# Unread TensorE products in the waits of the norms and of two attentions

### Which function is being tuned?

```python
def reference(...):
    x = first_block(x, norm_g, w_in, ..., w_o, final_norm_g)      # h = rms_norm(x); proj = h @ w_in; ...; rms_norm(x)
    return second_block(x, c_2, ...)

def second_block(x, ...):
    ...
    for i in range(DEPTH_2):
        mod = c_act @ ada_w[i] + ada_b[i]
        sh1, sc1, g1, sh2, sc2, g2 = [m[:, None, :] for m in jnp.split(mod, 6, axis=-1)]
        h = _rmsnorm(x, norm1_g[i]) * (1.0 + sc1) + sh1
        ...                                        # i = 0: top-k attention, i = 1: short convolution
        x = x + g1 * y
        h = _rmsnorm(x, norm2_g[i]) * (1.0 + sc2) + sh2
        x = x + g2 * _swiglu(h, ffn_w_gate[i], ffn_w_up[i], ffn_w_down[i])
    return x
```

### What does the change do?

`busy(n, tile)` issues n products of 512 columns into bank 7, whose results nobody reads, from a weight tile that is already split, or, with no tile, from columns that GpSimd sets to 1.0 at the start. `norm_stat` calls it with 5, 4 and 5 products; the norm in front of attention two, which is written out, with 5, 6 and 3; 30 stand at the very start. Eight more stand in front of the first scores of attention one, and `busy_heads(4)`, products of 256 columns, in front of the value products of eight steps of attention two.

```diff
@@ -318,6 +318,7 @@
         var_done, root_done, rinv_done = sem("var_done"), sem("root_done"), sem("rinv_done")
         stat_mm, t1_done, h_hi_done, h_lo_done = sem("stat_mm"), sem("t1_done"), sem("h_hi_done"), sem("h_lo_done")
         x_final = sem("x_final")
+        ones_done = sem("ones_done")
         u_done, gate_mm, gate_out = sem("u_done"), sem("gate_mm"), sem("gate_out")
         b2_done, root_b = sem("b2_done"), sem("root_b")
         ta_done, iu_done, states_done = sem("ta_done"), sem("iu_done"), sem("states_done")
@@ -546,13 +547,36 @@
                                       VC[:, at_col + n:at_col + n + 1].to_broadcast([P, P]), cs("ident"))
                 return mm
 
+            def busy(n, tile):
+
+                if tile is None:
+                    pe.wait_ge(ones_done, 1)
+                    w, moving = YA_hi[:, 0:P], YA_hi[:, 0:S]
+                else:
+                    pe.wait_ge(lo_done, tile.n * 2 + 1)
+                    at = 2 * tile.slot % 4 * HALF
+                    w, moving = W_hi[:, at:at + P], W_hi[:, at:at + S]
+                for _ in range(n):
+                    pe.matmul(ps[7][:], w, moving, start=True, stop=True)
+
+            def busy_heads(n):
+
+                pe.wait_ge(lo_done, T_AO2 * 2 + 1)
+                at = 2 * (T_AO2 % 4) % 4 * HALF
+                for _ in range(n):
+                    pe.matmul(ps[4][:, 2 * P:4 * P], W_hi[:, at:at + P], W_hi[:, at:at + 2 * P], start=True, stop=True)
+
             def early_sums(z):
                 return lambda k: square_sums(z, (SS,), False) if k == 5 else None
 
-            def norm_stat(z, need=None):
+            def norm_stat(z, tile, need=None):
+                if tile is not None:
+                    busy(5, tile)
                 square_sums(z, (ch(SQ, 1),), True, need)
+                busy(4, tile)
                 pe.wait_ge(rinv_done, z + 1)
                 stat_rows((z % 2) * 24 + 16, 2).then_inc(stat_mm, 1)
+                busy(5, tile)
 
             def gates(i):
                 j = U_ORDER[i]
@@ -642,9 +666,10 @@
                 mm.then_inc(pv_mm, 1)
 
 
+            busy(30, None)
             pe.wait_ge(consts_in, 16)
             square_sums(0, (SS,), False, (ss_step, 6))
-            norm_stat(0, (ss_step, 7))
+            norm_stat(0, None, (ss_step, 7))
             linear_pair(T_U, 0, 5)
             for t in range(T_U + 2, T_Q):
                 linear(Tile(t), H_hi, H_lo, own=t > 2)
@@ -653,6 +678,8 @@
             for c in range(1, 10):
                 linear(Tile(T_Q + c), H_hi, H_lo)
             values(Tile(T_V))
+            for _ in range(8):
+                pe.matmul(ps[7][:], H_hi[:, 0:P], ch(H_hi, 0), start=True, stop=True)
             pe.wait_ge(rope_done, 10)
             qk(0)
             linear(Tile(T_GA), H_hi, H_lo)
@@ -694,10 +721,13 @@
                 linear(Tile(T_WO + q), MG_hi, MG_lo,
                        first=(lambda k: (a_lo_done, 16 - 8 + k + 1)) if q == 0 else None,
                        between=(lambda k: square_sums(2, (SS, SSG), False) if k == 5 else None) if q == 7 else None)
+            busy(5, Tile(T_QKV2))
             square_sums(2, (ch(SQ, 0), ch(SQ, 1)), True)
+            busy(6, Tile(T_QKV2))
             pe.wait_ge(rinv_done, 3)
             stat_rows(44, 2).then_inc(stat_mm, 1)
             stat_rows(40, 6).then_inc(stat_mm, 2)
+            busy(3, Tile(T_QKV2))
 
 
             def head_columns(squares, at_col, bank):
@@ -849,6 +879,8 @@
                 if s == 17:
                     pe.wait_ge(head_var, 6)
                     pe.wait_ge(rope_done, 10 + 14)
+                if 16 < s <= 24:
+                    busy_heads(4)
                 if s > 16:
                     pv(s - 1)
                 if s == 16:
@@ -866,7 +898,7 @@
             for q in range(8):
                 linear(Tile(T_AO2 + q), YA_hi, YA2_lo, first=(lambda k: (y_lo_done, 32)) if q == 0 else None,
                        between=early_sums(3) if q == 7 else None)
-            norm_stat(3)
+            norm_stat(3, Tile(T_FFN0))
 
             def segment(t0, bodies, hi, lo, chunks=KC, first=None, pair=None, sums=None):
 
@@ -899,11 +931,11 @@
                                 sums=4 if layer == 0 and g == 2 else None)
 
             ffn(T_FFN0, 0, 2, 16)
-            norm_stat(4)
+            norm_stat(4, Tile(T_CONV))
             segment(T_CONV, 4, H_hi, H_lo, pair=3)
             segment(T_CONVB, 2, H_hi, H_lo)
             segment(T_CO, 2, B_hi, B_lo, first=lambda k: (a_lo_done, 16 + 22 + k + 1), sums=5)
-            norm_stat(5)
+            norm_stat(5, Tile(T_FFN1))
             ffn(T_FFN1, 1, 4, 16 + 22 + 8)
 
 
@@ -1349,6 +1381,7 @@
 
         @block.gpsimd
         def _(pool):
+            pool.memset(YA_hi[:, 0:S].bitcast(F32), 1.0).then_inc(ones_done, 1)
             pool.memset(HALF_NEG[:, 0:1], -0.5).then_inc(pool_chain, 1)
             for x in QX1[:2]:
                 pool.memset(x[:, :], 0.0).then_inc(pool_chain, 1)
```

### Where does the old version spend its time?

The page is one execution under the profiler, slowest core; times in us unless marked ns, Lnnn a source line. Parts: engine busy times, 40 slices in busy tenths (PEclk is TensorE's granted clock), DMA queues, the critical chain, the costliest instruction groups (busy, mean ns, idle before and its releaser), DMA issues.

```text
span 1734.7 us, 23016 instructions
## 1 busy us (share of the span) xinstructions
PE 1668.1 (96%) x7756; PEld 1329.5 (77%) x7756; DVE 1015.6 (59%) x2004; ACT 703.0 (41%) x1329; POOL 76.8 (4%) x61
## 2 busy tenths in 40 slices
PE   6999999999999998888999999999999899999999
PEld 5777777778877775467888888887888788888887
DVE  7788876665467797835655563466454533333334
ACT  5364676653343335753333323234223433332322
POOL 0020000000000073100000000000000000000000
PEclk9999999999999998999999999999999999999999
DMA  6453444444331120002455553352333233333333
GB/s 241 158 158 113 146 153 154 156 149 137 97 97 49 49 86 25 1 25 73 170 193 194 193 195 121 121 182 86 97 97 97 73 98 97 97 97 97 97 97 110
DMA packets 56775, 202.82 MB, mean 117 GB/s; under 512 B 6576, under 2 KB 6704, under 8 KB 56560
## 3 DMA queue, kind: packets, MB, share of 16 engines
q1 hardware_dynamic: 56688, 201.68, 35.5%
HBM read 198.38 MB, written 2.10 MB: 116 GB/s over the span
## 4 chain that ended last, share of the span: by engine, by line
PE 88%; DVE 6%; ACT 2%; issue 2%; DMA 1%; SPq 0%; POOL 0%; DVEq 0%; ACTq 0%; POOLq 0%
PE bank L480 25%; PE bank L482 25%; PE bank L481 25%; PE bank L584 2%; PE bank L639 2%; PE bank L618 1%; PE bank L523 1%; PE bank L524 1%; DVE W_lo L1433 1%; PE bank L538 1%; DVE SB L2042 1%; DVE AW L1447 1%; PE bank L725 1%; PE bank L744 1%; PE bank L526 1%
## 5 line engine op out<-in xcount | busy, mean ns | idle before, releaser
L480 PE MATMUL bank<-H_hi,W_hi 128*128 128x512 f32 x1336 | 534.5, 400 | 3.3 <-DVE W_lo L1433 2.2
L481 PE MATMUL bank<-H_lo,W_hi 128*128 128x512 f32 x1336 | 521.7, 390 | 0.0
L482 PE MATMUL bank<-H_hi,W_lo 128*128 128x512 f32 x1336 | 521.6, 390 | 0.0
L1433 DVE TENSOR_TENSOR W_lo<-RAW,W_hi 128x512 fp32r<-128x512 f32 x538 | 351.4, 692 | 180.6 <-ACT W_hi L919 164.4
L919 ACT ACTIVATE W_hi<-RAW 128x512 fp32r<-128x512 f32 x538 | 317.3, 625 | 271.6 <-PE bank L482 235.3
L480 PEld LDWEIGHTS bank<-H_hi,W_hi 128*128 128x128 f32 x1336 | 251.3, 188 | 73.4 <-issue 19.7
L481 PEld LDWEIGHTS bank<-H_lo,W_hi 128*128 128x128 f32 x1336 | 251.6, 188 | 54.4 <-issue 4.5
L482 PEld LDWEIGHTS bank<-H_hi,W_lo 128*128 128x128 f32 x1336 | 251.4, 188 | 53.2
L482 PE MATMUL bank<-A_hi,W_lo 128*128 128x512 f32 x352 | 137.1, 390 | 0.0
L481 PE MATMUL bank<-A_lo,W_hi 128*128 128x512 f32 x352 | 137.1, 390 | 0.0
L480 PE MATMUL bank<-A_hi,W_hi 128*128 128x512 f32 x352 | 137.1, 389 | 0.0
(11 more groups left out here) (263 smaller groups left out, 2007.8 us busy)
## 6 DMA issues: line engine op xcount, KB each, us to landing
RAW<-weights SPq DMA_DIRECT2D x269, 512.0 KB, 3.7
AW<-ada SPq DMA_DIRECT2D x100, 512.0 KB, 3.7
X<-x_t SPq DMA_DIRECT2D x4, 512.0 KB, 5.5
y_t<-X SPq DMA_DIRECT2D x8, 256.0 KB, 2.0
LW<-lru_w SPq DMA_DIRECT2D x1, 1024.0 KB, 12.6
QX<-QR SPq DMA_DIRECT2D x40, 16.0 KB
CROW<-crow SPq DMA_DIRECT2D x1, 512.0 KB, 10.7
ROPE<-rope SPq DMA_DIRECT2D x1, 512.0 KB, 13.4
```

The costliest lines, as they stand in the source:

```text
L480: pe.matmul(dst, wh, ch(hi, k), start=(k == 0), stop=False)
L481: pe.matmul(dst, wh, ch(lo, k), start=False, stop=False)
L482: mm = pe.matmul(dst, wl, ch(hi, k), start=False, stop=(k == chunks - 1))
L1433: dve.tensor_tensor(W_lo[:, w], RAW[:, c:c + HALF], W_hi[:, w], ALU.subtract).then_inc(lo_done, 1)
```

### How long did it take before?

| | |
|---|---|
| median of three runs | 1737.9 us |
| the profiled execution, first to last instruction | 1734.7 us |
| TensorE busy | 1668.1 us (96%) |
| VectorE busy | 1015.6 us (59%) |
| ScalarE busy | 703.0 us (41%) |
| mean granted TensorE clock | 0.985 of full |
| TensorE's share of the chain that ended last | 88% |

### What was expected?

TensorE was taken to bound the kernel almost everywhere. Terms of 1.9 + 7.5 + 2 + 1.5 = 13 us, with 2 us taken off for remaining clock dips, gave 1727 us, between 1721 and 1734 us.

### What happened to the run time?

The kernel now needs 0.68% less time.

The changed kernel takes 1725.3 us (1725.08 to 1728.4) against 1736.9 us of the kernel before beside it (1733.33 to 1741.28): a ratio of 0.9932, 95% interval 0.9919 to 0.9946, or 11.5 us less. The profiled execution spans 1723.5 us (1734.7 before), and its mean granted clock is 0.994 (0.985 before). The clock stands at one of two levels, 1.2 and 2.4 GHz (products of 512 columns start 0.43 or 0.23 us apart), so a mean of 0.985 over 1734.7 us is 0.015 x 2 x 1734.7 = 52 us at half clock, and 0.994 over 1723.5 us is 21 us.

What follows compares the result with a forecast made beforehand.

Steps and rivals of the forecast that it cites:

- some loss: Projections after the norm at 520 us, heavy on VectorE: part of that norm's 2.5 us is lost there, size not given.
- The reading of the clock: Around the norms: the clock falls because TensorE idles and rises once it works densely; fillers of 1.1, 0.9, 1.1 us fit.
- The four later norms: Second block's norms: 1.9 us at the 813 us norm, 2.5 us at each of the other three, slow for eight to eleven products.
- seven slow products at 0.2 us: First projection behind the norm at 813 us: about seven products save 0.2 us each if the clock holds.
- 2 us for places where the clock still dips: Whole kernel: 2 us taken off the 13 us sum for remaining dips of the clock.
- The start: Kernel start: 30 products fit ahead of the constants, which arrive at 11.54 us; about 2 us gained.
- Attention one: Attention one: almost no gain, since VectorE is full there.
- Attention two: Attention two: four half-width products before eight value steps, 0.45 us each in waits of about 0.8 us, may return 1.5 us.
- The rival: Fifteen places: clock falls anyway, fillers run at 0.43 us each, some 0.5 us added per place, 1745 us; slower given 0.04.

### Why the prediction came true, and which of its parts did not

**The main cause.** The kernel became 11.5 us faster (1736.9 to 1725.3 us) because the unread products (fillers) in TensorE's waits keep its clock from falling to half. Those in the waits of the four later norms alone bring 7.9 us (1738.6 to 1730.8 us, ratio 0.9952), those in attention two alone 2.9 us (1737.2 to 1734.3 us, ratio 0.9984). It is the work of the full products that does it: with tiny products, 2 columns instead of 512, in the waits of the norms, and all else of the change kept, 1735.1 us were left against 1738.6 us, and the clock fell in the norms again (0.81 from 1180 to 1190 us, 0.66 from 1370 to 1380 us, where the norms' products alone hold 1.00 in both stretches). In the profiled executions before and after, the time at half clock went from 52 to 21 us, and the span from 1734.7 to 1723.5 us: 0.36 us gained for each us at half clock, less than the half that a TensorE without waits would give. The 0.36 is too high if anything, because the profile of the kernel before gives a clock of 1.00 at the start, where the products come at half speed, and so its 52 us leave that stretch out.

The Trainium skill, in the page "TensorE: Matmul & The Clock Gate", section "Part 1: The HAM clock gate (the "warmup" mystery)", says that the throttled state is the default and that activity releases it. The runs agree in so far as products of full width in the waits kept the clock up. The busy share of the profile is no sign of it: with tiny products in attention two TensorE counted as busy for all of 670 to 680 us, at a clock of 0.52.

**What each part was worth in the traces.** Eight kernels were profiled, one execution each: before, after, and six with some of the parts. Their stretches can be sorted by whether the kernel has the part of the change that lies in the stretch; the tiny products stand by themselves.

| stretch, from the end of the one above unless said | without its products, us | with them, us | with tiny ones, us | gained on average, us | forecast, us |
|---|---|---|---|---|---|
| first norm: its first sum to the projection's last product | 20.2 to 21.1 (3 kernels) | 18.3 to 19.7 (4) | 20.95 | 1.5 | 2 |
| attention one: to its first value products | 149.7 to 152.8 (4) | 151.4 to 153.1 (4) | | -1.6 | almost nothing |
| norm at 520 us: to the projection's last product | 355.4 to 355.7 (2) | 353.3 to 354.9 (5) | 355.7 | 1.5 | 2.5, less some loss |
| attention two: first to last value products | 87.9 to 91.7 (3) | 85.2 to 87.9 (4) | 91.7 | 4.1 | 1.5 |
| norm at 813 us: to the projection's last product | 67.2 to 68.1 (2) | 65.7 (5) | 67.6 | 2.0 | 1.9 |
| norm at 1182 us: the same | 368.1 to 368.5 (2) | 366.3 to 366.4 (5) | 368.4 | 2.0 | 2.5 |
| norm at 1366 us: the same | 184.0 to 184.9 (2) | 181.9 to 182.5 (5) | 184.0 | 2.4 | 2.5 |

**The reading of the clock: right.** The prediction took the half-speed products behind each norm for the after-effect of TensorE's waits, and held that fillers which fit in them would stop it. In the norm that stood at 813 us the waits of 1.41 and 1.69 us shrank to 0.36 and 0.52 us, the transposes went from 1.12 to 0.65 us, and the first products came 0.23 us apart instead of 0.43.

**The four later norms, 1.9 and three times 2.5 us, 9.4 us in all: a little high.** They measured 7.9 us alone, and the traces sum to 7.8 us; the interval of the time (5.4 to 11.1 us) would allow 9.4 us too. The norm at 813 us came out as forecast, and the one at 520 us fell short most, for which the prediction had expected some loss. Two things are seen in the traces before and after. The first projection, paced by VectorE's two operations of 0.75 us for a chunk, got shorter by 1.1 us in the norm at 813 us (12.16 to 11.08 us from first to last product), where seven slow products at 0.2 us had promised 1.4 us. And the clock still fell in two of the four norms of the changed kernel's profiled execution; in the last one the fillers ran at half speed up to the start of the projection:

```profile
1357.72 1.10 PE L546 MATMUL bank<-CS,VC 128*128 128x128 f32 x4 [0.37 <-DVE VC L1515]
1358.47 2.48 PE L560 MATMUL bank<-W_hi 128*128 128x512 f32 x5
1360.75 0.60 PE L524 MATMUL bank<-H_hi,W_hi 128*128 128x512 f32 x1
```

The prediction had set aside 2 us for places where the clock still dips; the norms fell short of their terms by about that much (1.5 to 1.6 us).

**The start, about 2 us: near in size, but not by the 30 products.** The prediction counted on the 30 products, since they fit ahead of the constants. They fit, but TensorE then idled 1.65 us until the constants came at 12.3 us, did only sums of one column, and the clock fell; in the changed kernel's execution the nine fillers of that norm ran at half speed. What came out is that behind them the clock was back sooner, there at the projection's first product, and the stretch got shorter by 1.5 us on average. The 30 alone did nothing: in the kernel that has them, but tiny products in the norms, the stretch took 20.95 us, as without any. In the time this is too small to be seen: the kernel with start, attention one and norms (1729.2 us, ratio 0.9955) is no faster than with the norms alone (1730.8 us, ratio 0.9952).

**Attention one, almost nothing: not contradicted by the time.** Taking its eight products out of the changed kernel left it at 1726.0 us, ratio 0.9934 instead of 0.9932, with room for some 3 us either way in the intervals. In the traces attention one loses 1.6 us on average, and the reason can be read there. In five executions TensorE reached the second score products at full clock, waited 2.6 us for VectorE, and the clock fell; in the other three it had fallen some 8 us earlier, the wait was 1.0 to 1.3 us, and no fall followed. All four kernels with the eight products are among the five, but so is one without them.

**Attention two, 1.5 us: too low.** Alone its products brought 2.9 us (1737.2 to 1734.3 us), without them the changed kernel loses 3.9 us (1725.3 to 1729.2 us), and the traces give 4.1 us. The prediction gave no working for its 1.5 us. What it left out, as the traces suggest and no run tests, is that a step there is a loop through the engines, with TensorE in it four times (value products, scores, the spread of the sums, transposes), and the other engines wait for each. From one start of the value products to the next the first four steps took 5.2, 5.8, 4.65 and 5.8 us before, at a clock that was partly half, and 4.0, 4.25, 4.1 and 4.25 us after. The hold is not certain: near 672 us the clock fell in all four kernels without whole products there (0.52 to 0.72 from 670 to 680 us), and in two of the four with them (0.67 and 0.71), the two that lack whole products in the later norms.

**The rival, 1745 us through fillers that overrun at half speed: did not come about.** It needed the clock to fall all the same. Where it did, five fillers took 2.3 to 2.5 us, and in the last norm the way from the transposes to the first product of the projection grew from 2.51 to 3.03 us, the 0.5 us that the rival had feared for each place. But the rival needed this at fifteen places, and here the projection behind the fillers was at full clock from its second product on.

So the total was met because, by the traces, norms and start came out 2.1 us lower than forecast, attention one 1.6 us lower and attention two 2.6 us higher, with 2 us taken off ahead of time: a forecast of 11 us for 11.5 us, right in its mechanism, and partly lucky in its sum.

What stays open: why the clock of attention one falls in one execution near 152 us and in another near 160 us; whether the products of attention two hold the clock there only together with those of the norms; and whether the later fall of attention two, near 730 us, goes away through the products in the steps ahead of it (it came in all four kernels without them and in one of the four with them). The tiny products also multiply plain float32 constants where the full ones are declared float32r; width and type were not tried apart. Nor were the two halves of the norms' fillers.

### What carries over to other kernels?

Where TensorE bounds a kernel and its products come back at half speed behind a wait, unread products of full width in that wait are worth the half speed they prevent, provided that they end before the wait does; products of 2 columns were worth nothing here, though the profile called TensorE busy. Price such a change by the time at half clock in the stretch, and in a loop of several engines by every place where TensorE stands in the loop. And when the clock falls in different places from execution to execution, one pair of traces tells the mechanism and not the sizes: take these from medians with one part of the change at a time, and from the same stretch in the traces of all kernels that share it.

### What did the runs show of the hardware that was not expected?

- TensorE can be counted busy for 10.00 of 10 us and be at a clock of 0.52: products of 2 columns in the waits of attention two filled the record and did not hold the clock.
- The same instructions can meet the fall of the clock in different places: in attention one it fell near 152 us in the kernel before, and near 160 us in the kernel that differs from it only behind that place. The kernel before ran from 1732.8 us (mean clock 0.988) to 1743.2 us (0.982).
- At the start the page's clock reads full while TensorE is slow: in the kernel before it stood at 1.00 through the first 24 us, although the first projection began with products 0.43 us apart.
- A full-speed TensorE can earn itself a fall: in attention one, in each of the five executions in which it came to the second scores at full clock, it waited 2.6 us for VectorE and the clock fell; in the three in which the clock had fallen before, it waited 1.0 to 1.3 us and none followed.
